# Output projection in steps among the next block's gates, and all expert weights cast on chip

### Which function is being tuned?

```python
h = rms_norm(x, norm1_g)
z = h @ w_in                      # [glu_a | glu_b | pool_in | gate_conv | gate_pool]
gates = sigmoid(z[..., c3:] + b_gate)
merged = gates[..., :D] * y_conv + gates[..., D:] * y_pool
x = x + merged @ w_out
h = rms_norm(x, norm2_g)
aff = softmax(h @ w_router)                       # per token, 16 experts
top_val, top_idx = top_k(aff.T, 256)              # per expert and sequence
xg = h[top_idx]
hid = silu(xg @ w_gate[e]) * (xg @ w_up[e])
x = x + scatter_add((hid @ w_down[e]) * top_val)
g = sigmoid(rms_norm(x, norm3_g) @ w_ple_gate + b_ple_gate)
x = rms_norm(x + g * rms_norm(p @ w_ple, ple_norm_g), final_g)
```

### Which lines change?

Each tile's work (`tile_step`: transposition of the next sequence's tile, projection, transposition of the second norm's rows, routing) now follows every second channel group of the next block; only the last block's four tiles come after the gates. For that `mgs` has two buffers; `XC` has three instead of four and `hb` two instead of four; squares go to a buffer of their own (`junk`). The weight copies to DRAM, their buffers and semaphores are gone: all sixteen experts are read as fp32 and cast on chip by the rule that held for six (the first 24 pieces all on ScalarE, of the others one in three). The gate weights are loaded after the loop over the first sequence's 16 tiles, and `load_wu` for the second sequence after its last tile step.

```diff
-COPIED = (2, 3, 5, 6, 8, 9, 11, 12, 14, 15)
-DIRECT = tuple(x for x in range(NE) if x not in COPIED)
+DIRECT = tuple(range(NE))
...
     def sync_prog(e):
...
-                if x_ in COPIED:
-                    if x_ >= 2:
-                        e.wait_ge(C[("hg", "hu", "dn")[m]], 8 * (x_ - 1))
-                    src = W16[m][COPIED.index(x_)].rearrange("(k p) f -> p k f", p=128)
-                    e.dma_start(out=WE[sl][m][:], in_=src).then_inc(C["we%d" % (3 * sl + m)], 16)
-                else:
-                    for kp in range(4):
-                        n = 12 * DIRECT.index(x_) + 4 * m + kp
-                        if n >= NSTG:
-                            e.wait_ge(*cast_done(n - NSTG))
-                        src = W32[m][x_, kp * 256:(kp + 1) * 256, :].rearrange("(k p) f -> p k f", p=128)
-                        e.dma_start(out=stg[n % NSTG][:], in_=src).then_inc(C["stl%d" % (n % NSTG)], 16)
+                for kp in range(4):
+                    n = 12 * DIRECT.index(x_) + 4 * m + kp
+                    if n >= NSTG:
+                        e.wait_ge(*cast_done(n - NSTG))
+                    src = W32[m][x_, kp * 256:(kp + 1) * 256, :].rearrange("(k p) f -> p k f", p=128)
+                    e.dma_start(out=stg[n % NSTG][:], in_=src).then_inc(C["stl%d" % (n % NSTG)], 16)
...
     def gpsimd_prog(e):
...
-        def copy_weights(n):
-
-            for c in range(copied[0], min(copied[0] + n, NCOPY)):
-                k, m, hh = c // 6, c // 2 % 3, c % 2
-                r = slice(hh * 512, (hh + 1) * 512)
-                e.dma_start(out=W16[m][k, r, :], in_=W32[m][COPIED[k], r, :], max_dma_last_dim=2048).then_inc(C["cv%d" % (c % 4)], 16)
-            copied[0] = min(copied[0] + n, NCOPY)
...
-            if t % 4 == 3:
-                k = t // 4 * 2
-                src = w_in[k * 128:(k + 2) * 128, 1536:3584].rearrange("(k p) c -> p k c", p=128)
-                e.dma_start(out=Wgate[:, k:k + 2, :], in_=src).then_inc(C["wgal"], 16)
+        for k in range(0, 8, 2):
+            src = w_in[k * 128:(k + 2) * 128, 1536:3584].rearrange("(k p) c -> p k c", p=128)
+            e.dma_start(out=Wgate[:, k:k + 2, :], in_=src).then_inc(C["wgal"], 16)
...
     def tensor_prog(e):
...
+        def tile_step(s, i):
+
+            t = 16 * s + i
+            if s + 1 < NSEQ:
+                turn_x(t + 16, hb[i % 2])
+            if i % 4 == 0:
+                e.wait_ge(C["mg"], 8 * (t // 4 + 1))
+            project(t)
+            if i >= 1:
+                turn_h2(t - 1)
+            if i >= 2:
+                route(t - 2)
...
                     branches(s, b, j)
-                if s + 1 < NSEQ:
-                    for tl in range(4):
-                        turn_x(16 * (s + 1) + 4 * b + tl, hb[tl])
-                for tl in range(4):
-                    t = 4 * B + tl
-                    if tl == 0:
-                        e.wait_ge(C["mg"], 8 * (B + 1))
-                    project(t)
-                    if t % 16 >= 2:
-                        turn_h2(t - 2)
-                    if t % 16 >= 3:
-                        route(t - 3)
+                    if b > 0 and j % 2 == 1:
+                        tile_step(s, 4 * (b - 1) + j // 2)
+            for i in range(12, 16):
+                tile_step(s, i)
...
     def vector_prog(e):
...
+        def tile_step(s, i):
+            t = 16 * s + i
+            if i >= 1:
+                h2_row(t - 1)
+            if s + 1 < NSEQ:
+                if i + 1 < 16:
+                    next_normed(s, i + 1)
+                x_turned(t + 16)
+            e.wait_ge(C["xc%d" % (i % 3)], 16 * tiles3(t + 1, i % 3))
+            for h in range(2):
+                hs = slice(h * 512, (h + 1) * 512)
+                e.wait_ge(C["wo"], 2 * t + h + 1)
+                e.tensor_tensor(out=XC[i % 3][:, hs], in0=psf(ring.at("wo", t, h)), in1=XC[i % 3][:, hs], op=ALU.add).then_inc(C["x1a"], 1)
+            if i >= 2:
+                logits(t - 2)
```

More of the change, by code:

```diff
@@ L30, with tiles3 @@
 NSTG = 3
-COPIED = (2, 3, 5, 6, 8, 9, 11, 12, 14, 15)
-DIRECT = tuple(x for x in range(NE) if x not in COPIED)
+DIRECT = tuple(range(NE))
 GROUPS = (3, 2, 1, 0)
-NCOPY = 6 * len(COPIED)
 def pool_steps(g):
     return 2 * g + 8 if g else 6
+def tiles3(n, q):
+    return sum(i % 16 % 3 == q for i in range(n))
 npool = sum(pool_steps(g) for g in GROUPS)
@@ L110, in build @@
     VD = dram("v_scr", [NSEQ, 512, S], BF16, "Internal")
-    W16 = [dram("w16_%d" % m, [len(COPIED), D, D], BF16, "Internal") for m in range(3)]
     W32 = (w_eg, w_eu, w_ed)
@@ L174, in build @@
     XA = [rc.take("XA%d" % i, [128, D], F32) for i in range(2)]
-    hb = [rc.take("hb%d" % i, [128, D], BF16) for i in range(4)]
-    XC = [None, None] + [rc.take("XC%d" % i, [128, D], F32) for i in (2, 3)]
+    hb = [rc.take("hb%d" % i, [128, D], BF16) for i in range(2)]
+    XC = [None, None, rc.take("XC2", [128, D], F32)]
+    mgs = [None, rc.take("mg1", [128, 8, 512], BF16)]
     h2t = [rc.take("h2t%d" % i, [128, D], BF16) for i in range(2)]
@@ L185, in build @@
     rg = Bump(nc, base, R0 + 32 * K, 206 * K)
-    mgs = rg.take("mgs", [128, 8, 512], BF16)
+    mgs[0] = rg.take("mg0", [128, 8, 512], BF16)
     sgc = [rg.take("sgc%d" % i, [128, 512], F32) for i in range(2)]
@@ L190, in build @@
         XC[i] = rg.take("XC%d" % i, [128, D], F32)
+    junk = rg.take("junk", [128, D], BF16)
     rx = Bump(nc, base, R0 + 32 * K, 206 * K)
@@ L281, in weights_ready @@
     def weights_ready(e, x_, m):
-        if x_ in COPIED:
-            e.wait_ge(C["we%d" % (3 * (x_ % 2) + m)], 16 * sum(y <= x_ and y % 2 == x_ % 2 for y in COPIED))
-        else:
[L286 to L289, removed]
+        n = 12 * DIRECT.index(x_) + 4 * m + 3
+        e.wait_ge(C["wca"], casts(n, True))
+        if n >= FIRST:
+            e.wait_ge(C["wcd"], casts(n, False))
     def sync_prog(e):
@@ L322, in load_xc @@
                 t = 16 * s + i
[L323 to L326, removed]
+                if i >= 3:
+                    e.wait_ge(C["x1st%d" % (i % 3)], 16 * (tiles3(16 * s + i, i % 3)))
+                    e.wait_ge(C["h2"], t - 2)
+                e.dma_start(out=XC[i % 3][:], in_=x_ph[s, i]).then_inc(C["xc%d" % (i % 3)], 16)
             def load_next(f):
@@ L346, in sync_prog @@
             load_xc(2)
-            load_xc(3)
-            if s + 1 < NSEQ:
-                load_next(2)
-                load_next(3)
             for i in range(16):
                 t = 16 * s + i
[L353 to L358, removed]
+                if s + 1 < NSEQ and i + 2 < 16:
+                    load_next(i + 2)
                 if i >= 1:
                     store_h2(t - 1)
+                    if i + 2 < 16:
+                        load_xc(i + 2)
+                e.wait_ge(C["x1a"], 2 * (t + 1))
+                e.dma_start(out=X1_ph[s, i], in_=XC[i % 3][:]).then_inc(C["x1st%d" % (i % 3)], 16)
             store_h2(16 * s + 15)
@@ L365, in sync_prog @@
         e.wait_ge(C["rt"], NTT)
-        for j in range(4):
-            e.wait_ge(C["x1st%d" % j], 128)
+        for j in range(3):
+            e.wait_ge(C["x1st%d" % j], 16 * tiles3(32, j))
         for j in range(2):
             e.wait_ge(C["h2st%d" % j], 256)
-        for j in range(4):
-            e.wait_ge(C["cv%d" % j], 16 * NCOPY // 4)
         for x_ in range(NE):
-            sl = x_ % 2
             for m in range(3):
-                if x_ in COPIED:
-                    if x_ >= 2:
-                        e.wait_ge(C[("hg", "hu", "dn")[m]], 8 * (x_ - 1))
-                    src = W16[m][COPIED.index(x_)].rearrange("(k p) f -> p k f", p=128)
-                    e.dma_start(out=WE[sl][m][:], in_=src).then_inc(C["we%d" % (3 * sl + m)], 16)
-                else:
-                    for kp in range(4):
-                        n = 12 * DIRECT.index(x_) + 4 * m + kp
-                        if n >= NSTG:
-                            e.wait_ge(*cast_done(n - NSTG))
-                        src = W32[m][x_, kp * 256:(kp + 1) * 256, :].rearrange("(k p) f -> p k f", p=128)
-                        e.dma_start(out=stg[n % NSTG][:], in_=src).then_inc(C["stl%d" % (n % NSTG)], 16)
+                for kp in range(4):
[4 more added lines that the diff above has]
+                    e.dma_start(out=stg[n % NSTG][:], in_=src).then_inc(C["stl%d" % (n % NSTG)], 16)
         e.wait_ge(C["wca"], casts(12 * len(DIRECT) - 1, True))
@@ L425, in root_x @@
             root(stA, t, C["rowrs"])
-        copied = [0]
-        def copy_weights(n):
-            for c in range(copied[0], min(copied[0] + n, NCOPY)):
-                k, m, hh = c // 6, c // 2 % 3, c % 2
-                r = slice(hh * 512, (hh + 1) * 512)
-                e.dma_start(out=W16[m][k, r, :], in_=W32[m][COPIED[k], r, :], max_dma_last_dim=2048).then_inc(C["cv%d" % (c % 4)], 16)
-            copied[0] = min(copied[0] + n, NCOPY)
         def load_wu():
@@ L475, in gpsimd_prog @@
```

(122 more changed lines are left out.)

### Where does the old version spend its time?

The page is one execution under the profiler, slowest core; times in us unless marked ns, Lnnn a source line. Parts: engine busy times, 40 slices in busy tenths (PEclk is TensorE's granted clock), DMA queues, the critical chain, the costliest instruction groups (busy, mean ns, idle before and its releaser), DMA issues.

```text
span 2475.3 us, 26446 instructions; the slowest of 8 cores (2391.7 to 2475.3 us)
## 1 busy us (share of the span) xinstructions
PE 1692.7 (68%) x8552; PEld 788.6 (32%) x8552; DVE 1073.1 (43%) x1306; ACT 742.6 (30%) x1125; POOL 424.0 (17%) x569
## 2 busy tenths in 40 slices
PE   3682968776838887300049988989899995676764
PEld 2341433332424343200024434444344442222221
DVE  4632634446534443599942222222223221455555
ACT  2131523322324232243012121221222221556564
POOL 3221201111211000100011212211222121122221
PEclk8896988897969998655569989989999997878787
DMA  9959878796498777993017788777987856133331
GB/s 219 163 80 112 155 141 188 154 162 97 72 123 132 126 127 133 169 285 144 0 35 182 219 248 222 210 210 215 272 226 224 237 117 160 59 114 105 106 109 57
DMA packets 192181, 378.06 MB, mean 153 GB/s; under 512 B 27056, under 2 KB 99376, under 8 KB 192048
## 3 DMA queue, kind: packets, MB, share of 16 engines
q0 software_dynamic: 86880, 130.60, 35.9%
q1 hardware_dynamic: 105168, 245.78, 31.7%
HBM read 376.89 MB, written 142.61 MB: 210 GB/s over the span
## 4 chain that ended last, share of the span: by engine, by line
PE 37%; DMA 30%; DVE 18%; issue 7%; ACT 6%; POOL 1%; DVEq 0%; SPq 0%; ACTq 0%; POOLq 0%
DMA x_scr<-ye,idxT 12%; PE ps L572 12%; PE ps L772 5%; PE ps L778 5%; DMA v_scr<-vst 3%; DVE ti L1292 3%; DVE affT L1294 3%; DVE tv L1290 3%; PE ps L789 3%; PE ps L655 3%; DMA XA<-x 3%; PE ps L806 3%; DMA h_scr<-h2t 3%; DMA vS<-v_scr 3%; DMA XS<-x 2%
## 5 line engine op out<-in xcount | busy, mean ns | idle before, releaser
L772 PE MATMUL ps<-xgT,we 128*128 128x512 bf16 x1024 | 254.7, 394 | 34.1 <-ACT ye L1017 33.0
L572 PE MATMUL ps<-hT,Wgate 128*128 128x512 bf16 x1024 | 247.4, 399 | 3.7 <-ACT h2T L897 3.7
L778 PE MATMUL ps<-xgT,we 128*128 128x512 bf16 x1024 | 246.6, 384 | 0.0
L789 PE MATMUL ps<-we,hidT 128*128 128x512 bf16 x1024 | 228.5, 385 | 11.8 <-DVE hidT L1326 11.8
L536 POOL DMA_INDIRECT x_scr<-ye,idxT x64 | 102.5, 1602 | 629.1 <-DVE ye L1338 284.3
L1338 DVE TENSOR_SCALAR ye<-ps,tvT 128x512 f32<-128x512 f32 x64 | 48.1, 751 | 345.5 <-DMA x_scr<-ye,idxT 255.4
L806 PE MATMUL ps<-Wpg,h3T 128*128 128x512 bf16 x512 | 169.7, 491 | 38.2 <-DVE pT L1365 38.2
L1326 DVE TENSOR_TENSOR hidT<-ps,sge 128x512 bf16<-128x512 f32 x128 | 87.5, 689 | 235.6 <-PE ps L778 170.7
L739 PE MATMUL ps<-ident_f,tif 32*128 32x32 f32 x4 | 1.0, 394 | 235.4 <-DVE tif L1296 235.4
L772 PEld LDWEIGHTS ps<-xgT,we 128*128 128x128 bf16 x1024 | 101.7, 100 | 165.4 <-issue 53.3
L572 PEld LDWEIGHTS ps<-hT,Wgate 128*128 128x128 bf16 x1024 | 104.0, 102 | 136.5 <-issue 28.0
(11 more groups left out here) (148 smaller groups left out, 2436.1 us busy)
## 6 DMA issues: line engine op xcount, KB each, us to landing
we<-w SPq DMA_DIRECT2D x30, 2048.0 KB, 16.2
stg<-w_exp_gate SPq DMA_DIRECT2D x24, 1024.0 KB
stg<-w_exp_up SPq DMA_DIRECT2D x24, 1024.0 KB
stg<-w_exp_down SPq DMA_DIRECT2D x24, 1024.0 KB
w<-w_exp_gate POOLq DMA_DIRECT2D x20, 1024.0 KB, 26.0
w<-w_exp_up POOLq DMA_DIRECT2D x20, 1024.0 KB, 28.4
w<-w_exp_down POOLq DMA_DIRECT2D x20, 1024.0 KB, 29.7
XC<-x SPq DMA_DIRECT2D x32, 512.0 KB, 13.9
```

Of the source, the lines that this page charges most:

```text
L572: r = e.matmul(psf(bk), lhsT=W[:, k, c0:c0 + 128], rhs=hT[:, k, b * 512:(b + 1) * 512], start=(k == 0), stop=(k == 7))
L772: r = e.matmul(psf(bk), lhsT=Wg[:, k, fs], rhs=xgT[:, k, :], start=(k == 0), stop=(k == 7))
L778: r = e.matmul(psf(bk), lhsT=Wu_[:, k, fs], rhs=xgT[:, k, :], start=(k == 0), stop=(k == 7))
L789: r = e.matmul(psf(bk), lhsT=hidT[:, f, q * 128:(q + 1) * 128], rhs=Wd[:, f, h * 512:(h + 1) * 512], start=(f == 0), stop=(f == 7))
```

### How fast was the old version?

| | us |
|---|---|
| median of 3 executions | 2489.96 |
| lowest, highest | 2483.0, 2601.09 |
| the profiled execution's own time | 2477.01 |
| its span on the slowest core (core 0) | 2475.3 |
| TensorE matmul busy | 1692.7 (68%) |
| VectorE, ScalarE, GpSimd busy | 1073.1, 742.6, 424.0 |
| moved by DMA | 378.06 MB, mean 153 GB/s |
| mixer, from the trace (two sequences) | about 0 to 1018 |
| top-k (VectorE alone), then experts | about 1018 to 1270, then to 2063 |
| last stage | 2063 to the end |

### What happened to the run time?

The kernel now needs 2.9% less time.

The kernel after takes 2415.82 us (median of 4 executions, 2405.95 to 2426.99) against 2489.64 us before (4 executions of before by then): a ratio of 0.9713, 95% interval 0.9643 to 0.9784. The profiled execution took 2405.95 us, with a span of 2404.1 us on its slowest core, core 1, against 2475.3 us on core 0 before. Executions that ran some per cent longer than the others, with a lower granted clock on the cores of one die, are left out of the ratios and ranges given here.

A forecast was written before the change was run, and what follows sets the result against it. The prediction took TensorE's waits for data to bound the mixer and waits for transfers to bound the experts: -135 us in the mixer and +100 us in the experts give -35 us, 2455 us from 2490, range 2370 to 2550 us.

The forecast's parts named there:

- the spread of the projection: Mixer: six of eight block ends leave the chain, hidden behind gate groups; three quarters of 99.5 us for h2T, 75 us.
- the end of the copies: Mixer: copies and early gate weights no longer compete with vS, stores of v and first x tiles; 45 and 15 us.
- the mixer's term: Mixer, on the chain leading to the top-k: waits for h2T, vS and hbs shrink, together 135 us removed.
- the second sequence's block end: Mixer: 29 us for 18.34 us of matrix work, set against 47 us for 27.48 us while the copies run.
- The copies' other price: Convolution and start of the mixer: an estimated 45 of 77.7 us for vS and 15 of 35.5 us for hbs.
- the 45 us: Convolution: the part of TensorE's 77.7 us wait for vS expected to go without the copies' competition.
- The 15 us for the start: Start of the mixer: the part of TensorE's 35.5 us wait for hbs expected to go.
- The expert stage: Ten experts load fp32 instead of bf16: 10 times 7 us plus about 30 us for contention, 100 us more.
- The rival in the prediction: Expert stage bound by bytes: 65 us per period at 240 GB/s, kernel about 2565 us; slower by over 2%: 0.22.
- The 274 GB/s of a stretch that only reads weights: Measured rate before the change, taken to speak for expert periods of 57 to 60 us rather than 65.
- The rival's sum: Expert stage if bound by bytes: 14 times 15 us, 210 us more.

### Why was the prediction right in its range and wrong in its parts?

**The main cause of the outcome is the traffic of the weight copies in the mixer.** Taking the copies away and leaving the projection at the block ends brought the kernel to 2422.97 us, 0.975 of before, and ended the mixer at 833.6 us instead of 1017.5; the whole change reached 2415.82 us, 0.9713 of before, and 821.3 us. Of the 196.2 us that the mixer became shorter, 183.9 come from the copies alone. This does not hang on which core was the slowest: on the mean of the eight cores the mixer ended at 986.9 us before, 833.1 without the copies and 818.6 after. Against that, the expert stage grew by 121.3 us. That it is traffic was tried the other way round: with 60 plain copies that nobody uses, issued by ScalarE, in the kernel without the casting ones, the mixer ended at 1134.3 us and the kernel took 2695.22 us.

**The total** was forecast as 2455 us, -35 us, and came as 2415.82 us, -74 us: inside the range of 2370 to 2550 us and on the right side, but at twice the size. That the sum came out as near as this is in part luck: the spread of the projection was credited with 75 us, of which about 12 were there, the end of the copies (with the gate weights) with 60, where 184 were there, and the two errors have opposite signs.

**The step that failed** is the mixer's term, 135 us where 196.2 were measured, and with it who earns it. The prediction took 75 us, three quarters of TensorE's wait for the transposed norm rows (h2T), as the gain of spreading the projection, because the wait stood at the block ends. But what stood behind the wait was transfers: an x tile or a norm row took 14 to 15 us while the copies ran. With the copies gone and the old order kept they took 5.6 to 6.6 us and the wait fell from 99.5 to 23.2 us. The chain of the kernel before names it at such a block end (start us, us, what):

```profile
851.28 1.29 DVE h2t L1173
852.62 14.90 DMA h_scr<-h2t
867.88 0.75 issue
868.82 0.92 ACT h2T L897
870.23 8.16 PE ps L572 x32
```

The norm row is made, its store takes 14.90 us, and only then do the activation and the next block's products go on. The activation behind the store is the sum of squares of the tile two further on: in the kernel before it writes its squares into `h2t`, the buffer that is still being stored, and the activation that makes `h2T` stands behind it in ScalarE's program. ScalarE's waits in the blocks of the first sequence, 246 to 564 us, name this store and the x tile (total us, times, longest us):

```profile
ACT h2t L956 <- DMA h_scr<-h2t: 49.2, 11, 10.2
ACT hb L831 <- DMA XA<-x: 47.9, 11, 8.5
```

The change takes this wait off ScalarE as well, since squares go to `junk`; no run tries that part by itself. The prediction read the last name of the wait (h2T, by ScalarE) and moved the work that waits, instead of following the wait back to the store. It also set the second sequence's block end, 29 us, against the first one's 47 us "while the copies run", but they ran in both: GpSimd issued copies from 79.5 to 1011.9 us, and the store above is in the second sequence.

**The spread of the projection by itself** was worth 12 us of the mixer without the copies, together with the later gate weights and the new buffers. With the copies present it was worth nothing: with the new order and the copies put back the kernel took 2491.8 us, 1.0024 times before (0.9984 to 1.0064), and the mixer ended at 1023.0 us against 1017.5 (on the mean of the eight cores at 1014.9 against 986.9). There the blocks gained 60 us, but the pooling weights of the second sequence, now issued last behind the copies, were awaited for 53.5 us, and the second sequence's pooling and convolution took 15 us longer.

**The copies' other price** had been put at 45 us for the convolution's input and 15 us, with the gate weights, for the first x tiles. The first blocks began 46.4 us sooner without the copies (245.8 to 199.4 us), while the gate weights were still loaded early; loading them late left that at 199.7. TensorE's wait for the convolution's input, 77.7 us before, is no longer among its waits, and the second sequence's pooling and convolution took 144 us instead of 169, which the 45 us did not hold. The 15 us for the start were too many: the wait for the first normed tiles was 35.5 us before, 34.7 with the gate weights early and no copies, and 29.2 after.

**The expert stage** was put at 100 us more and grew by 121. The mechanism held: an expert with fp32 loads takes longer, and over 13 experts the period went from 50.9 us on the mean before to 59.3 after. The rival in the prediction, that 15.7 MB per expert at 240 GB/s make 65 us, had the right limit and too low a rate: the kernel after moved 266 GB/s. The 274 GB/s of a stretch that only reads weights, from which the prediction took 57 to 60 us, came nearer. The rival's sum was too high besides: four of its fourteen periods already had fp32 loads before, at 57 us each, so that 65 us would have added 10 x 15 + 4 x 8 = 182 us, not 210. Both causes in the stage are sized by a run. With half of the weight bytes left out and all casts kept the stage took 764.5 us instead of 940.1, so the casts in the activations' way are not what sets it. With five staging buffers instead of three it took 889.3, and the DMA engines were busy for 0.98 of thirteen experts instead of 0.93: 51 of the 121 us are the price of three buffers. The other 70 us are put down to the bytes, as what is left when the engines are busy almost throughout.

On the link from copies to slow tiles: the traces show it only as latencies (14.2 to 15.4 us against 3.0 to 4.3). The Trainium skill, "DMA: Bandwidth & Descriptors", section "Queues, rings and completion order", says that each DMA engine takes packets in turn from all queues that have work for it. The slow tiles agree, on SyncE's queue while the load was on GpSimd's, and as well when it was on ScalarE's (19.4 to 21.4 us). How such turns add up to 10 us and more per tile no run here shows.

**What stays open:** how the copies' price parts between DMA engines and DRAM, whether their issue on GpSimd had a small share, and why plain copies of the same sum of reads and writes ended the mixer 117 us later than the casting ones. The time on the DMA engines does not explain it: by the pages' shares, the casting copies held all 16 engines for an estimated 506 us (0.359 x 2475.3 - 0.159 x 2404.1) and the plain ones for 454 us (0.168 x 2702.5). What four `XC` buffers would have given to the new order was not run either.

### What carries over to other kernels?

A background transfer that is on no chain can still set the pace: before crediting a wait to the order of the work, follow it back to the transfer behind it and compare that transfer's time with a stretch where the background is quiet. Work moved from a busy stage to another is paid there by bytes and by the depth of its buffers, so size the buffers of the stage that gets it together with the move: here two more staging buffers made the expert stage 51 us shorter. And an order that hides waits is worth little once the waits themselves are gone.

### What was not expected of the hardware?

With the copies running, the cores of one execution of the same program drift apart. Spans and granted clocks of the kernel before, two of its cores, and then the same two after:

```profile
core 0: 2475.3 us, clock 0.835
core 1: 2391.7 us, clock 0.850
```

```profile
core 0: 2394.0 us, clock 0.843
core 1: 2404.1 us, clock 0.846
```

Before, the mixer ended between 934.5 us (core 1) and 1021.0 us (core 5); after, all eight lie between 813.8 and 822.3 us. Over the executions on record the longest and the shortest span of one execution lay 52 to 124 us apart before, 15 to 36 us after, 16 to 32 us with only the copies taken away, and 83 to 113 us beside the plain copies; with the copies put back into the new order it was 16 to 71 us. Which core comes early changes: core 1 of the kernel before took between 2378.2 and 2479.2 us.

In the two executions above the change cost core 1 12 us: its mixer gained 113 us and its experts lost 131. On the mean of the eight cores the span fell from 2438.9 to 2398.1 us, 41 us, and on the slowest core by 71 us. So some 30 us of the gain come from the metric, which counts the slowest core alone, and before the slowest core was one of those whose mixer the copies had delayed most.

With every core streaming weights, the best rate that the slowest core held over thirteen experts was 280 GB/s, at a DMA share of 0.98, with five staging buffers. The Trainium skill, "HBM Reference", section "Specifications (TRN2)", gives a core's share as about 358 GB/s when both cores of a pair stream; with scatters and gathers among the loads this case stayed below it, and the measurement decides.
